# The relative bias as contiguous 6 KB rows, and x loaded as two blocks of rows, in a streamed transformer layer on 8 cores

## The chip, the cores and the metric

The kernel runs on all 8 cores of one Trainium2 chip. The cores do not exchange data. The metric is the device time in microseconds of the slowest core; each execution gives one such time. Engines are named as in the profile: PE (matmul) with PEld (its weight loads), DVE, ACT, POOL, and SP, which here only issues transfers.

## The reference, cut to what matters

One layer over a sequence of 256 tokens with 2,048 channels, float32:

```
h  = rms(x) * g
proj = h @ w_in                    # q, k, v of branches a and b, three inputs of branch c
A: chunked attention, 16 heads of 128, own chunk of 64 and the 8 before,
   s = q.k * scale + rel_bias[head, clip(query - key, -128, 128) + 128]
B: differential attention, 8 heads, block-causal mask, no bias
C: gated causal convolution of width 3
x  = x + (gA*A + gB*B + gC*C) @ w_o,   g* = sigmoid(h @ w_gate + b_gate)
x  = x + relu(rms(x) @ w_mlp1)^2 @ w_mlp2
```

For a query row t of a chunk and a key column in a window of 256 keys whose last 64 are the chunk itself, the distance is t + 192 - key. For the first 64 key columns it is at least 129, so the bias there is the clipped value, the same for every query and key of a head.

## The kernel before

Each core takes one chunk of 64 tokens (4 chunks) and one of two parts (it matters only for the last product), and computes from a window of 256 rows `xw`: the chunk and the 192 rows before it, zeros where there are none. The window has NB = 2 blocks of 128 rows. Every core reads nearly all the weights: 304 tiles of 128 x 2048 float32 (1 MB), laid out by the host in the order of use, go through a ring `raw` of RING = 8 slots (lines 333 to 355). SP issues them in order; from the ninth on it first waits (line 309 or 307) until PE, or for key tiles DVE's split, has finished with the slot. All transfers stand in SP's one queue.

The order of work follows the weights. Four pair stages (`PAIRS`) of 16 steps each compute keys for the whole window (line 391 to 393, three products each of weights and rows split in a high and a low part, by ACT at line 703 and DVE at line 961) and a product of the chunk's own rows (line 366) in turn; a pair stage takes 24 tiles. Behind the second stands the stream c_g, behind the fourth x_c, both with an additional product for the halo rows (line 380). Then come the other streams of `SOLO`: g_c, v_b, b_g, v_a, o, up and down.

Around the change:

- SP loads `first` (identity, gains, taps), then x in four transfers of 512 columns for both blocks (line 338), then weights. Behind weight tile ("own", 0, 3) go the constants, behind ("own", 0, 9) the gate biases and `copy_own_x` (line 324, from x in SBUF to x_own), behind ("own", 1, 9) `load_rel` (line 330).
- PE turns x (`turn_x`, line 404), two column tiles of 128 at a time with both blocks; every second one waits for the next quarter of x. ACT (`x_high`, line 712) and DVE (`x_low`, lines 974 and 977) make hT and own_h from it. ACT's `x_squares` (line 722) reads a block of x at steps 5 and 7 of the first pair.
- `load_rel` writes rel [128, 8 heads, 256], which lies in `wide`: partition h*64 + t holds the bias of query t for heads of half h, as a run of 256 values from the extended table rel_ext (16 rows of 384), starting one value further for each t. So it is read backwards in keys: `rel[:, m, ::-1]`.
- POOL adds the mask to rel for all keys (line 1299) in one instruction, and DVE adds rel to the scores of branch a (`biased_scores`, line 1038), one instruction for each of 8 heads, during the last four steps of the stream x_c. The row maximum, ACT's exponentials and the turned probabilities follow.

Of the kernel before, what the change touches and what calls it, by code (L numbers as in the profile page):

```python
# [25 lines left out]
CHUNK, HD, P = 64, 128, 128  # L26
WINDOW, CORES = 256, 8
# [43 lines left out]
def build_trunk(nc, t):  # L71
# [7 lines left out]
    N = 512  # L79
    KT = D // P  # L80
    NB = WINDOW // P
    MH = HALF // HD
    BH = MH // 2
    EXT = t["rel_ext"].shape[1]
    EPS = 1e-6
    SCALE = HD ** -0.5
    LAMBDA_INIT = 0.8 - 0.6 * math.exp(-0.3 * 0)
# [21 lines left out]
    with ctx:  # L109
# [3 lines left out]
        def sem(name):  # L113
            return ctx.enter_context(nc.semaphore(name))
# [40 lines left out]
        def columns(array, widths):  # L155
            ends = np.cumsum(widths)
            return [array[:, end - width:end] for width, end in zip(widths, ends)]

        ident, gains_norm, gains, pick, lam_cols, tap_cols = columns(first, [P, 2 * KT, 4, 2, 4, 3 * KT])
        tap = tap_cols.rearrange("p (j m h) -> p j m h", j=3, h=2)  # L160
        norm_g = gains_norm.rearrange("p (i k) -> p i k", i=2)
        half_rows, pair_sum, ones, mask, sub_g = columns(consts, [P, CHUNK, CHUNK, WINDOW, 2 * HD])
# [2 lines left out]
                      for a in (hT_hi, hT_lo))  # L165
        pT_hi, pT_lo = (a[:, :, :].rearrange("p a n -> p (a n)").rearrange("p (m b q) -> p m b q", b=NB, q=P)
                        for a in (w_hi, w_lo))
        rel = wide[:, 0:2, :].rearrange("p a (m k) -> p (a m) k", k=WINDOW)
        mix, y = keys[:, 0, :], keys[:, 1, :]
        bias_rows = wide[:, 2, :]  # L170
        convT, termT = (wide[:, i, :].rearrange("p (m h c) -> p m h c", m=MH, h=2) for i in range(2))
# [27 lines left out]

        raw_full = [sem(f"raw_full{i}") for i in range(RING)]  # L200
        last_full = sem("last_full")
        x_in = [sem(f"x_in{i}") for i in range(4)]
        first_in, consts_in = sem("first_in"), sem("consts_in")
        gateb_in, x_own_in, rel_in = sem("gateb_in"), sem("x_own_in"), sem("rel_in")
        stored = sem("stored")
# [43 lines left out]
        def bank_of(name, i):  # L249
            return side[:, SIDE.index((name, i)) % 2, :]  # L250
# [50 lines left out]
        @block.sync  # L301
        def _(sp):
            def wait_for_slot(n):

                kind, i, k = LOADS[n - RING]
                if kind == "keys":
                    sp.wait_ge(*split_done(i, 2 * k + 1))
                else:
                    sp.wait_ge(*consumed(kind, i, k))

            def row_pair(ap, i):
                return ap[i * ROW_STEP:i * ROW_STEP + 2, :]

            def load_gate_biases():
                for g in range(3):
                    sp.dma_start(row_pair(bias_rows, g),
                                 t["b_gate"][0, g * D:(g + 1) * D].rearrange("(h n) -> h n", h=2)) \
                        .then_inc(gateb_in, 16)

            def copy_own_x():  # L320
                for i in range(4):
                    sp.wait_ge(x_in[i], 16)
                for h in range(2):
                    sp.dma_start(x_own[h * CHUNK:(h + 1) * CHUNK, :], x[CHUNK:P, NB - 1, h * HALF:(h + 1) * HALF]) \
                        .then_inc(x_own_in, 16)

            def load_rel():

                for h in range(2):
                    sp.dma_start(rel[h * CHUNK:(h + 1) * CHUNK, :, :],  # L330
                                 bass.AP(t["rel_ext"].tensor, h * MH * EXT + CHUNK + 1,
                                         [[1, CHUNK], [EXT, MH], [1, WINDOW]])).then_inc(rel_in, 16)

            xw = t["xw"].rearrange("(b p) d -> p b d", p=P)
            sp.dma_start(first[:, :], t["first"]).then_inc(first_in, 16)
            for i in range(4):
                cols = slice(i * N, (i + 1) * N)
                sp.dma_start(x[:, :, cols], xw[:, :, cols]).then_inc(x_in[i], 16)
            for n, at in enumerate(LOADS):
                if n >= RING:  # L340
                    wait_for_slot(n)
                rows, slot, full = weights[n * P:(n + 1) * P, :], raw[:, n % RING, :], raw_full[n % RING]
                if n < len(LOADS) - 1:
                    sp.dma_start(slot, rows).then_inc(full, 16)  # L344
                else:

                    sp.dma_start(slot[:, 0:HALF], rows[:, 0:HALF]).then_inc(full, 16)
                    sp.dma_start(slot[:, HALF:D], rows[:, HALF:D]).then_inc(last_full, 16)
                if at == ("own", 0, 3):
                    sp.dma_start(consts[:, :], t["consts"]).then_inc(consts_in, 16)  # L350
                elif at == ("own", 0, 9):
                    load_gate_biases()
                    copy_own_x()
                elif at == ("own", 1, 9):
                    load_rel()
            sp.wait_ge(result_done, 1)
            sp.dma_start(t["out"], result).then_inc(stored, 16)
            sp.wait_ge(stored, 16)

        @block.tensor  # L360
        def _(pe):
# [43 lines left out]
                done.then_inc(side_full[n % 2], 1)  # L405

            def turn_x(i):
                if i % 2 == 0:
                    pe.wait_ge(x_in[i // 2], 16)
                turn("xT", i, [x[:, b, k * P:(k + 1) * P] for k in (2 * i, 2 * i + 1) for b in range(NB)])  # L410

            def own_rows():
# [282 lines left out]
        def _(act):  # L695
# [18 lines left out]
                done.then_inc(x_hi, 1)  # L714

            def x_squares(b):
                if b == 0:
                    for i in range(4):
                        act.wait_ge(x_in[i], 16)
                else:  # L720
                    act.wait_ge(ssx_done, 1)
                nc.scalar.activation(scratch, x[:, b, :], ACT.Square, accum_out=ss_x[:, b:b + 1]) \
                    .then_inc(ssx_done, 1)
# [231 lines left out]
        def _(dve):  # L955
# [72 lines left out]
            def biased_scores(br, i):  # L1028
                name = "scores_" + br
                if i == 0:  # L1030
                    dve.wait_ge(rq_done, "ba".index(br) + 1)
                    if br == "a":
                        dve.wait_ge(rel_ready, 1)
                dve.wait_ge(*full_of(name, i))
                for j in range(2):
                    m = 2 * i + j
                    add = rel[:, m, ::-1] if br == "a" else mask[:, :]
                    done = nc.vector.scalar_tensor_tensor(
                        out=s[:, m, :], in0=bank_of(name, i)[:, j * WINDOW:(j + 1) * WINDOW],
                        scalar=r_q[:, m:m + 1], in1=add, op0=MUL, op1=ADD)  # L1040
                done.then_inc(read_of(name, i)[0], 1)

            def row_max(br):
# [219 lines left out]
        @block.gpsimd  # L1263
        def _(pool):
            nc.gpsimd.memset(neg_half[:, :], -0.5).then_inc(half_set, 1)
            pool.wait_ge(half_set, 1)

            def rsqrt(dst, src, n, wait, count, done):
                pool.wait_ge(wait, count)
                nc.gpsimd.tensor_tensor(dst[:, :], src[:, :], neg_half[:, 0:n], ALU.pow).then_inc(done, 1)  # L1270

            def convolve():

                for i in (2, 3):
                    pool.wait_ge(*read_of("scores_a", i))
                for name, i in (("uT", 0), ("uT", 1), ("uhT", 0)):
                    pool.wait_ge(*read_of(name, i))

                def tapped(dst, back):
                    scale = tap[:, 2 - back, :, :].unsqueeze(3).to_broadcast([P, MH, 2, CHUNK])  # L1280
                    return nc.gpsimd.tensor_tensor(dst, uT[:, :, :, 2 - back:2 - back + CHUNK], scale, MUL)

                tapped(convT, 0).then_inc(conv, 1)
                for back in (1, 2):
                    if back == 2:
                        pool.wait_ge(conv, 3)
                    tapped(termT, back).then_inc(conv, 1)
                    pool.wait_ge(conv, 2 * back)
                    nc.gpsimd.tensor_tensor(convT, convT, termT, ADD).then_inc(conv, 1)

            rsqrt(r_x, ms_x, NB, msx_done, 1, rx_done)
            for branch_no in range(2):
                rsqrt(r_k, ms_k, NB * MH, msk_done, 2 * branch_no + 1, rk_done)
                rsqrt(r_q, ms_q, MH, msq_done, branch_no + 1, rq_done)
                rsqrt(r_k, ms_k, NB * MH, msk_done, 2 * branch_no + 2, rk_done)
                if branch_no == 0:
                    pool.wait_ge(rel_in, 32)
                    pool.wait_ge(consts_in, 16)
                    nc.gpsimd.tensor_tensor(rel, rel, mask[:, ::-1].unsqueeze(1).to_broadcast([P, MH, WINDOW]), ADD) \
                        .then_inc(rel_ready, 1)  # L1300
            convolve()
            rsqrt(r_b, ms_b, BH, msb_done, 1, rb_done)
            rsqrt(r_1, ms_1, 1, *read_of("ss1", 0), r1_done)


def first_columns(norm_gains, gains, lam, taps, part):

    pick = np.repeat(np.eye(2, dtype=np.float32)[part:part + 1], P, 0)
    return np.concatenate([np.eye(P, dtype=np.float32), norm_gains, gains, pick, lam, taps], 1)


def constants(mask, sub_g):
# [102 lines left out]
```

## Time and profile before

| | |
|---|---|
| median of 3 runs | 986.34 us (986.05 to 1077.74) |
| the profiled execution | 987.16 us |
| its span on the slowest core, core 5 | 985.6 us |
| spans of the other cores | 976.2 to 982.1 us |
| PE busy in the span | 838.0 us (85%) |
| DVE, ACT, POOL busy | 156.4, 199.0, 33.3 us |
| the transfer queue of SP | 323.25 MB, 97.8% of the 16 DMA engines' span |

The profile is one execution. Its page shows the slowest core; the trace holds all eight. A busy PE is one with matmuls in flight, and the busy share of the DMA engines does not say how fast they move; that is the GB/s beside it.

### The profile page before, as it was taken

To read this page: it belongs to the slowest core of one execution; us is meant where nothing else is said; L and a number is where in the kernel's file an instruction comes from. 1 tells how busy PE (TensorE), PEld (TensorE's weight loads), DVE (VectorE), ACT (ScalarE), POOL (GpSimd) and SP (SyncE) were. 2 spreads that over 40 slices of the span, in tenths; PEclk is the share of its full clock that TensorE was granted. 3 is DMA by queue.
4 is the path that set the end of the run, shared out by engine and by line. 5 is a ranking of instruction groups with operands and counts; after the bars stand their busy time and mean duration, and the time that the engine had idled before them with its cause. 6 is when DMAs were issued, how large, how long until landed. Compare 5 with 4: busy or idle time off the path is not lost.

```text
span 985.6 us, 11089 instructions; the slowest of 8 cores (976.2 to 985.6 us)
## 1 busy us (share of the span) xinstructions
PE 838.0 (85%) x4300; PEld 410.5 (42%) x4300; DVE 156.4 (16%) x208; ACT 199.0 (20%) x444; POOL 33.3 (3%) x20
## 2 busy tenths in 40 slices
PE   3999998999999999999999999987666667665666
PEld 1656565434556565234555458462112122121121
DVE  2242321203332213112111112011000000000000
ACT  2241732422425523512121011000000000000000
POOL 0000100200000100100040000000000000000000
PEclk9999999999999999999999999999999999999999
DMA  8999999999999999889999999999999999999996
GB/s 270 335 318 339 339 290 346 342 342 326 339 341 340 335 332 330 280 277 322 343 342 337 334 343 332 338 342 336 341 339 341 341 330 346 340 339 337 345 338 214
DMA packets 46719, 323.96 MB, mean 329 GB/s; under 512 B 5062, under 2 KB 6214, under 8 KB 7884
## 3 DMA queue, kind: packets, MB, share of 16 engines
q1 hardware_dynamic: 46668, 323.25, 97.8%
q8 instruction: 36, 0.59, 0.2%
q14 instruction: 15, 0.12, 0.0%
HBM read 322.44 MB, written 0.26 MB: 327 GB/s over the span
## 4 chain that ended last, share of the span: by engine, by line
PE 48%; DMA 48%; SPq 2%; ACT 1%; issue 1%; DVE 0%; ACTq 0%; DVEq 0%
DMA raw<-weights_dram 48%; PE acc_own L366 16%; PE acc_win L366 6%; PE acc_win L494 4%; PE acc_win L391 4%; PE acc_win L392 3%; PE acc_win L393 3%; PE acc_win L380 3%; PE side L478 2%; PE side L479 2%; PE side L480 2%; PE side L404 1%; SPq L344 1%; PE side L452 1%; PE side L505 1%
## 5 line engine op out<-in xcount | busy, mean ns | idle before, releaser
L366 PE MATMUL acc_own<-raw,own_h 128*64 128x512 f32 x896 | 212.8, 610 | 14.8 <-DMA raw<-weights_dram 11.8
L366 PE MATMUL acc_win<-raw,kT 128*64 128x512 f32 x512 | 125.9, 609 | 65.7 <-DMA raw<-weights_dram 65.2
L366 PEld LDWEIGHTS acc_own<-raw,own_h 128*64 128x64 f32 x896 | 60.7, 138 | 131.8 <-issue 130.1
L961 DVE TENSOR_TENSOR w_lo<-raw,w_hi 128x1024 fp32r<-128x1024 f32 x64 | 77.9, 1225 | 220.4 <-ACT w_hi L703 207.5
L703 ACT ACTIVATE w_hi<-raw 128x1024 fp32r<-128x1024 f32 x64 | 67.0, 1055 | 191.3 <-DMA raw<-weights_dram 113.3
L391 PE MATMUL acc_win<-w_hi,hT_hi 128*128 128x512 f32 x256 | 103.5, 404 | 0.0
L392 PE MATMUL acc_win<-w_hi,hT_lo 128*128 128x512 f32 x256 | 100.0, 390 | 0.0
L393 PE MATMUL acc_win<-w_lo,hT_hi 128*128 128x512 f32 x256 | 99.9, 390 | 0.0
L366 PEld LDWEIGHTS acc_win<-raw,kT 128*64 128x64 f32 x512 | 36.5, 137 | 149.5 <-issue 149.5
L366 PE MATMUL acc_own<-raw,kT 128*64 128x512 f32 x256 | 62.0, 601 | 37.7 <-DMA raw<-weights_dram 37.7
L366 PE MATMUL acc_win<-raw,own_h 128*64 128x512 f32 x256 | 60.2, 610 | 6.7 <-DMA raw<-weights_dram 4.6
L391 PEld LDWEIGHTS acc_win<-w_hi,hT_hi 128*128 128x128 f32 x256 | 48.1, 188 | 35.9 <-issue 26.8
L393 PEld LDWEIGHTS acc_win<-w_lo,hT_hi 128*128 128x128 f32 x256 | 48.0, 188 | 10.4
L392 PEld LDWEIGHTS acc_win<-w_hi,hT_lo 128*128 128x128 f32 x256 | 48.2, 188 | 9.0
L366 PEld LDWEIGHTS acc_own<-raw,kT 128*64 128x64 f32 x256 | 18.3, 136 | 80.1 <-issue 80.1
L1261 DVE TENSOR_TENSOR kT<-acc_win,kT 128x512 f32<-128x512 f32 x1 | 0.7, 692 | 286.6 <-PE acc_win L366 286.6
L478 PE MATMUL side<-w_hi,hT_hi 128*128 128x512 f32 x96 | 40.0, 417 | 0.0
L479 PE MATMUL side<-w_hi,hT_lo 128*128 128x512 f32 x96 | 37.7, 392 | 0.0
L480 PE MATMUL side<-w_lo,hT_hi 128*128 128x512 f32 x96 | 37.4, 389 | 0.0
L366 PEld LDWEIGHTS acc_win<-raw,own_h 128*64 128x64 f32 x256 | 18.0, 139 | 42.3 <-issue 42.3
L380 PE MATMUL acc_win<-raw,own_h 128*32 128x512 f32 x256 | 30.8, 598 | 0.0
L478 PEld LDWEIGHTS side<-w_hi,hT_hi 128*128 128x128 f32 x96 | 18.0, 187 | 19.9 <-issue 16.7
(135 smaller groups left out, 497.3 us busy)
## 6 DMA issues: line engine op xcount, KB each, us to landing
raw<-weights_dram SPq DMA_DIRECT2D x303, 1024.0 KB, 21.1
x<-xw_dram SPq DMA_DIRECT2D x4, 512.0 KB, 9.1
wide<-rel_ext_dram SPq DMA_DIRECT2D x2, 512.0 KB, 21.1
raw<-weights_dram SPq DMA_DIRECT2D x2, 512.0 KB, 19.9
x_own<-x SPq DMA_DIRECT2D x2, 256.0 KB, 19.7
consts<-consts_dram SPq DMA_DIRECT2D x1, 384.0 KB, 22.8
out_dram<-kT SPq DMA_DIRECT2D x1, 256.0 KB, 2.6
first<-first_dram SPq DMA_DIRECT2D x1, 109.0 KB, 2.2
```

The lines of the kernel that those rows point to most:

```text
L344: sp.dma_start(slot, rows).then_inc(full, 16)
L366: done = nc.tensor.matmul(acc[h * CHUNK:(h + 1) * CHUNK, c * N:(c + 1) * N], stationary, moving[:, (h * cols + c) * N:(h * cols + c + 1) * N],
L380: done = nc.tensor.matmul(acc_halo[name][j * HALO:(j + 1) * HALO, :], own_h[:, k, 0:HALO], moving[:, j * N:(j + 1) * N], start=(k == 0), s ...
L391: nc.tensor.matmul(o, hT_hi[:, k, tokens], w_hi[:, r, cols], start=(k == 0), stop=False)
L392: nc.tensor.matmul(o, hT_lo[:, k, tokens], w_hi[:, r, cols], start=False, stop=False)
L393: done = nc.tensor.matmul(o, hT_hi[:, k, tokens], w_lo[:, r, cols], start=False, stop=(k == KT - 1))
L478: nc.tensor.matmul(o, h_hi[:, b, tile], pT_hi[:, heads, b, :], start=(b == 0), stop=False)
L479: nc.tensor.matmul(o, h_lo[:, b, tile], pT_hi[:, heads, b, :], start=False, stop=False)
L480: done = nc.tensor.matmul(o, h_hi[:, b, tile], pT_lo[:, heads, b, :], start=False, stop=(b == NB - 1))
L494: done = nc.tensor.matmul(acc[h * CHUNK:(h + 1) * CHUNK, m * width:(m + 1) * width], mixed(k)[:, (2 * m + h) * CHUNK:(2 * m + h + 1) * CHU ...
L703: nc.scalar.activation(w_hi[:, n % SPLIT, :], raw[:, slot_of("keys", i, k // 2), (k % 2) * HALF:(k % 2 + 1) * HALF], ACT.Copy).then_inc(sp ...
L961: nc.vector.tensor_tensor(w_lo[:, n % SPLIT, :], raw[:, slot_of("keys", i, k // 2), (k % 2) * HALF:(k % 2 + 1) * HALF], w_hi[:, n % SPLIT, ...
```

## The change

The host now lays out the bias of branch a itself. For the 192 nearer key columns it writes `rel_near`, one row of 8 x 192 values (6 KB) for each of the 128 partitions, in the order of the keys. For the 64 farthest columns, where the distance is clipped, it adds one column for each of the 8 heads of a partition to `first`. The core loads rel_near in one transfer, at the same place of SP's order; POOL adds the mask in one instruction for the near part, and makes the far part from mask and column in a second. DVE adds the bias of a head in two instructions (64 and 192 columns), so 16 in place of 8. Apart from this x is loaded as two transfers of 128 whole rows (8 KB) in place of four of 512 columns (2 KB a row and block); PE's first transpose waits for both.

```diff
+        rel_flat = wide[:, 0:2, :].rearrange("p a n -> p (a n)")
+        rel_near = rel_flat[:, 0:MH * NEAR].rearrange("p (m k) -> p m k", m=MH)
+        rel_far = rel_flat[:, MH * NEAR:MH * WINDOW].rearrange("p (m k) -> p m k", m=MH)
...
             def copy_own_x():
-                for i in range(4):
-                    sp.wait_ge(x_in[i], 16)
+                sp.wait_ge(x_in[NB - 1], 16)
...
             def load_rel():
-                for h in range(2):
-                    sp.dma_start(rel[h * CHUNK:(h + 1) * CHUNK, :, :],
-                                 bass.AP(t["rel_ext"].tensor, h * MH * EXT + CHUNK + 1,
-                                         [[1, CHUNK], [EXT, MH], [1, WINDOW]])).then_inc(rel_in, 16)
+                sp.dma_start(rel_flat[:, 0:MH * NEAR], t["rel_near"]).then_inc(rel_in, 16)
...
-            for i in range(4):
-                cols = slice(i * N, (i + 1) * N)
-                sp.dma_start(x[:, :, cols], xw[:, :, cols]).then_inc(x_in[i], 16)
+            for b in range(NB):
+                sp.dma_start(x[:, b, :], xw[:, b, :]).then_inc(x_in[b], 16)
...
             def turn_x(i):
-                if i % 2 == 0:
-                    pe.wait_ge(x_in[i // 2], 16)
+                if i == 0:
+                    for b in range(NB):
+                        pe.wait_ge(x_in[b], 16)
...
-                    add = rel[:, m, ::-1] if br == "a" else mask[:, :]
-                    done = nc.vector.scalar_tensor_tensor(
-                        out=s[:, m, :], in0=bank_of(name, i)[:, j * WINDOW:(j + 1) * WINDOW],
-                        scalar=r_q[:, m:m + 1], in1=add, op0=MUL, op1=ADD)
+                    parts = ((0, CHUNK, rel_far[:, m, :]), (CHUNK, WINDOW, rel_near[:, m, :])) if br == "a" \
+                        else ((0, WINDOW, mask[:, :]),)
+                    for lo, hi, add in parts:
+                        done = nc.vector.scalar_tensor_tensor(
+                            out=s[:, m, lo:hi], in0=bank_of(name, i)[:, j * WINDOW + lo:j * WINDOW + hi],
+                            scalar=r_q[:, m:m + 1], in1=add, op0=MUL, op1=ADD)
...
-                    nc.gpsimd.tensor_tensor(rel, rel, mask[:, ::-1].unsqueeze(1).to_broadcast([P, MH, WINDOW]), ADD) \
+                    nc.gpsimd.tensor_tensor(rel_near, rel_near,
+                                            mask[:, CHUNK:WINDOW].unsqueeze(1).to_broadcast([P, MH, NEAR]), ADD) \
+                        .then_inc(rel_ready, 1)
+                    nc.gpsimd.tensor_tensor(rel_far, mask[:, 0:CHUNK].unsqueeze(1).to_broadcast([P, MH, CHUNK]),
+                                            far_bias.unsqueeze(2).to_broadcast([P, MH, CHUNK]), ADD) \
                         .then_inc(rel_ready, 1)
...
+def near_bias(rel):
+    t, key = np.arange(CHUNK)[:, None], np.arange(CHUNK, WINDOW)[None, :]
+    far = rel.shape[1] // 2
+    near = rel[:, np.minimum(t + WINDOW - CHUNK - key, far) + far]
+    return near.reshape(2, rel.shape[0] // 2, CHUNK, WINDOW - CHUNK).transpose(0, 2, 1, 3).reshape(P, -1)
...
-        "rel_ext": np.pad(rel, ((0, 0), (0, 3 * P - rel.shape[1])), mode="edge"),
+        "rel_near": near_bias(rel),
...
+    far_bias = np.repeat(rel[:, -1].reshape(2, -1), CHUNK, 0)
```

## Rows read from the trace of the kernel before

**Rows 1.** The page, slices of the span, core 5; then its count of packets
```profile
DMA  8999999999999999889999999999999999999996
GB/s 270 335 318 339 339 290 346 342 342 326 339 341 340 335 332 330 280 277 322 343 342 337 334 343 332 338 342 336 341 339 341 341 330 346 340 339 337 345 338 214
DMA packets 46719, 323.96 MB, mean 329 GB/s; under 512 B 5062, under 2 KB 6214, under 8 KB 7884
```
**Rows 2.** Windows, core 5: stretch, busy PE, PEld, DVE, ACT, POOL, clock, DMA, GB/s
```profile
395.00:430.00 35.00, 33.11 (x180) 9.50 (x172) 4.79 (x3) 16.79 (x42) 2.90 (x1) 0.95 0.83 265
700.00:970.00 270.00, 173.43 (x722) 52.37 (x720) 0.00 (x0) 9.23 (x12) 0.00 (x0) 0.99 1.00 339
```
**Rows 3.** Line 380 on PE, core 5, then core 1: ns, first and last start
```profile
L380 PE MATMUL acc_win<-raw,own_h x256: 592/592/617, 188.3 to 445.9; 128*32 128x512 f32 x128
...
L380 PE MATMUL acc_win<-raw,own_h x256: 592/592/617, 187.0 to 444.1; 128*32 128x512 f32 x128
```
**Rows 4.** Spans and granted clock of the cores
```profile
core 1: 982.1 us, clock 0.997
...
core 5: 985.6 us, clock 0.993
```
**Rows 5.** Waits of PE for weights, 100 to 445 us, core 5, then 1: us, times, longest
```profile
PE acc_own L366 <- DMA raw<-weights_dram: 3.3, 2, 3.1
...
PE acc_own L366 <- DMA raw<-weights_dram: 0.3, 1, 0.3
```
**Rows 6.** Timeline of PE, core 5: start, us, what [idle before it, and releaser]
```profile
8.78 1.94 PE L404 MATMUL side<-first,x 128*128 128x128 f32 x8 [8.78 <-DMA x<-xw_dram]
...
15.97 3.68 PE L366 MATMUL acc_own<-raw,own_h 128*64 128x512 f32 x8 [1.22 <-DMA raw<-weights_dram]
22.33 1.94 PE L366 MATMUL acc_own<-raw,own_h 128*64 128x512 f32 x8 [2.68 <-DMA raw<-weights_dram]
...
73.39 1.94 PE L366 MATMUL acc_own<-raw,own_h 128*64 128x512 f32 x8 [1.10 <-DMA raw<-weights_dram]
...
151.57 1.94 PE L366 MATMUL acc_own<-raw,own_h 128*64 128x512 f32 x8
156.58 3.46 PE L366 MATMUL acc_own<-raw,own_h 128*64 128x512 f32 x8 [3.07 <-DMA raw<-weights_dram]
```
**Rows 7.** Windows where the bias lands, core 5 (two rows), then core 1
```profile
135.00:145.00 10.00, 10.00 (x50) 6.44 (x48) 2.45 (x2) 3.27 (x4) 0.00 (x0) 1.00 1.05 221
135.00:160.00 25.00, 21.93 (x95) 12.71 (x93) 4.90 (x4) 5.85 (x7) 0.00 (x0) 0.94 1.02 296
...
135.00:145.00 10.00, 10.00 (x50) 6.42 (x48) 2.29 (x3) 3.10 (x5) 0.00 (x0) 1.00 1.05 233
```
**Rows 8.** Timeline of SP behind the bias load, core 5
```profile
125.57 12.34 SPq L344 DMA_DIRECT2D raw<-weights_dram  x3
```
**Rows 9.** The page, DMA issues: count, KB each, median us to landing
```profile
raw<-weights_dram SPq DMA_DIRECT2D x303, 1024.0 KB, 21.1
```
**Rows 10.** Windows of the start, cores 5, 1 and 0 in this order
```profile
3.00:15.00 12.00, 3.02 (x12) 2.28 (x12) 2.56 (x8) 2.85 (x5) 0.00 (x0) 1.00 0.97 277
...
3.00:15.00 12.00, 3.03 (x12) 2.28 (x12) 2.56 (x8) 2.85 (x5) 0.00 (x0) 1.00 0.96 245
...
3.00:15.00 12.00, 3.02 (x12) 2.28 (x12) 2.56 (x8) 2.85 (x5) 0.00 (x0) 1.00 1.02 299
```
**Rows 11.** Line 1038 on DVE, core 5, branch b then a: ns, starts
```profile
L1038 DVE SCALAR_TENSOR_TENSOR s<-side,r_q,consts x8: 473/479/484, 221.2 to 231.4; 128x256 f32<-128x256 f32 x8
L1038 DVE SCALAR_TENSOR_TENSOR s<-side,r_q,wide x8: 474/480/484, 433.3 to 443.4; 128x256 f32<-128x256 f32 x8
```
**Rows 12.** Timelines of POOL and DVE, core 5
```profile
194.63 4.55 POOL L1299 TENSOR_TENSOR wide<-wide,consts 128x2048 f32<-128x2048 f32 x1
...
440.44 0.88 DVE L1038 SCALAR_TENSOR_TENSOR s<-side,r_q,wide 128x256 f32<-128x256 f32 x2 [3.71 <-PE side L452]
...
459.68 0.75 DVE L1025 TENSOR_SCALAR x<-side,first 128x512 f32<-128x512 f32 x1 [5.78 <-PE side L480]
```

More of the change, by code:

```diff
@@ L83, in build_trunk @@
     BH = MH // 2
-    EXT = t["rel_ext"].shape[1]
+    NEAR = WINDOW - CHUNK
     EPS = 1e-6
@@ L157, in columns @@
             return [array[:, end - width:end] for width, end in zip(widths, ends)]
-        ident, gains_norm, gains, pick, lam_cols, tap_cols = columns(first, [P, 2 * KT, 4, 2, 4, 3 * KT])
+        ident, gains_norm, gains, pick, lam_cols, tap_cols, far_bias = columns(
+            first, [P, 2 * KT, 4, 2, 4, 3 * KT, MH])
         tap = tap_cols.rearrange("p (j m h) -> p j m h", j=3, h=2)
@@ L167, in build_trunk @@
                         for a in (w_hi, w_lo))
-        rel = wide[:, 0:2, :].rearrange("p a (m k) -> p (a m) k", k=WINDOW)
+        rel_flat = wide[:, 0:2, :].rearrange("p a n -> p (a n)")
+        rel_near = rel_flat[:, 0:MH * NEAR].rearrange("p (m k) -> p m k", m=MH)
+        rel_far = rel_flat[:, MH * NEAR:MH * WINDOW].rearrange("p (m k) -> p m k", m=MH)
         mix, y = keys[:, 0, :], keys[:, 1, :]
@@ L201, in build_trunk @@
         last_full = sem("last_full")
-        x_in = [sem(f"x_in{i}") for i in range(4)]
+        x_in = [sem(f"x_in{b}") for b in range(NB)]
         first_in, consts_in = sem("first_in"), sem("consts_in")
@@ L716, in x_squares @@
             def x_squares(b):
[L717 to L720, printed above, removed]
+                act.wait_ge(x_in[b], 16)
+                if b > 0:
                     act.wait_ge(ssx_done, 1)
@@ L1032, in biased_scores @@
                     if br == "a":
-                        dve.wait_ge(rel_ready, 1)
+                        dve.wait_ge(rel_ready, 2)
                 dve.wait_ge(*full_of(name, i))
@@ L1296, in _ @@
                 if branch_no == 0:
-                    pool.wait_ge(rel_in, 32)
+                    pool.wait_ge(rel_in, 16)
                     pool.wait_ge(consts_in, 16)
-                    nc.gpsimd.tensor_tensor(rel, rel, mask[:, ::-1].unsqueeze(1).to_broadcast([P, MH, WINDOW]), ADD) \
+                    nc.gpsimd.tensor_tensor(rel_near, rel_near,
[3 more added lines that the diff above has]
+                                            far_bias.unsqueeze(2).to_broadcast([P, MH, CHUNK]), ADD) \
                         .then_inc(rel_ready, 1)
@@ L1303, in _, with first_columns @@
             rsqrt(r_1, ms_1, 1, *read_of("ss1", 0), r1_done)
-def first_columns(norm_gains, gains, lam, taps, part):
+def near_bias(rel):
[3 more added lines that the diff above has]
+    return near.reshape(2, rel.shape[0] // 2, CHUNK, WINDOW - CHUNK).transpose(0, 2, 1, 3).reshape(P, -1)
+def first_columns(norm_gains, gains, lam, taps, far_bias, part):
     pick = np.repeat(np.eye(2, dtype=np.float32)[part:part + 1], P, 0)
-    return np.concatenate([np.eye(P, dtype=np.float32), norm_gains, gains, pick, lam, taps], 1)
+    return np.concatenate([np.eye(P, dtype=np.float32), norm_gains, gains, pick, lam, taps, far_bias], 1)
 def constants(mask, sub_g):
@@ L1401 @@
             "weights": weights[part],
-            "first": first_columns(norm_gains, gains, lam, taps, part),
+            "first": first_columns(norm_gains, gains, lam, taps, far_bias, part),
             "consts": constants(np.where(key + (chunk + 1) * CHUNK < WINDOW, NEG, 0.0).astype(np.float32),
```

## The prediction

> **What bounds the kernel now.** First I read the slices of the page, for the engine that is never idle: the DMA engines' busy share is 9 tenths in nearly every slice, with three weak places in the rate, slice 0 (270 GB/s), slice 5 (290) and slices 16 and 17 (280, 277) [rows 1]. 324 MB at the 339 GB/s of the long undisturbed stretch 700 to 970 us [rows 2] is 956 us of a span of 985.6, so some 30 us are lost, and the question is which loss this change touches and whether it comes back.
>
> Second, the windows around slices 16 and 17. From 395 to 430 us the DMA share falls to 0.83, while PE is busy 33.1 of 35 us [rows 2]. There all eight ring slots are full and SP waits for PE to free one. So in this place PE sets the time, and everything behind it hangs on when PE gets through. The last halo matmul (L380, the end of that stage) starts at 445.9 us on core 5 and 444.1 on core 1 [rows 3]; their spans are 985.6 and 982.1 [rows 4]. The differences are 539.7 and 538.0: behind the stage each core needs nearly the same time for its stream. The kernel's time is thus (PE's end of the front part) + 538 or so.
>
> Third, what PE waits for in the front part. A load of 1.049 MB is 3.1 us at 339 GB/s, and in the pair stages PE needs about as long for it, for it hardly ever waits for one: from 100 to 445 us core 5 waits 3.3 us in all for weights, 3.1 of it once; core 1 waits 0.3 us [rows 5]. The one wait of core 5 is at 153.5 us, before the matmuls of 156.58 [rows 6], just behind the relative bias transfer. This is the key to the case: a DMA saving ahead of 395 us is worth only what PE waited for it.
>
> **Relative bias load, from two transfers to one.** Before, rel is read as 2 x 64 rows x 8 heads = 1,024 packets of 1 KB, 1.049 MB. After, it is 128 rows of 6 KB (8 heads x 192 keys x 4 B), 0.786 MB; "first" grows by 8 columns, 4 KB, which is nothing. The rate over 135 to 145 us is 221 GB/s, and over 135 to 160, with the rebound, 296 [rows 7]. Against 339 that is 25 x 43 / 339 = 3.2 us lost to short rows; the 0.262 MB not read are 0.8 us more. Bounds: if 6 KB rows ran no better than 1 KB ones, 0.8 us stays; if they run like the weights' 8 KB rows, 4.0 us. I take 4.0, since 6 KB is nearest to 8 KB. On SP the three issues of weights behind it held the queue for 12.34 us [rows 8], which eases too; but that is hidden, because about 21 us of loads are queued (a load's median time to landing [rows 9]).
>
> The Trainium skill speaks against this part: "DMA: Bandwidth & Descriptors", Specifications, has a row with 512 B as the least transfer for line rate, so that 1 KB rows would already be at it. By that only the bytes would count, 0.8 us instead of 4.0. The 221 GB/s say otherwise here, unless something other than row length makes the dip (a rival below).
>
> What PE gets back of the 4.0 us: on core 5 it can use 3.07 us of waiting plus the slow clock behind it. The eight matmuls at 156.58 took 3.46 us, eight alike at 151.57 took 1.94 [rows 6], and the granted clock of 135 to 160 us is 0.94 [rows 7]: behind 3 us in which PE stood idle, the clock fell from 2.4 to 1.2 GHz for a while. That is 3.07 + 1.52 = 4.6 us to recover, DMA gives 4.0, so 3.9 to 4.0 us: take 3.9. Core 1 recovers only its 0.3 us [rows 5]; the rest turns into more ring-full time at 395 to 430 us.
>
> **x as two blocks of rows.** Before: four transfers, 1,024 packets of 2 KB. After: two, 256 packets of 8 KB, same 2.1 MB. From 3 to 15 us the rates are 277 GB/s (core 5), 245 (core 1), 299 (core 0) [rows 10]. Against 339 the loss is 12 x 62 / 339 = 2.2 us, 3.3 and 1.4. Since core 0 does 299 with the same 2 KB rows, row length is not all of it. Bounds: 0 (the rate is a matter of starting) and the whole 2.2 or 3.3. I take the middle way, that every core gets to core 0's level: 0.8 us on core 5, 1.9 on core 1. These pass to PE in full, since the matmuls at 22.33 us waited 2.68 us for weights and those at 73.39 another 1.10 [rows 6].
>
> The price: PE's first transposes now wait for all of x. On core 5 the first piece let PE begin at 8.78 us, and the first weight matmuls began at 15.97 after 1.22 us of waiting for DMA [rows 6]. Between x and these matmuls lie thus 5.97 us of transposes, ACT and DVE work. With the 2.2 MB of "first" and x at today's 277 or 245 GB/s from 3 us on, x is in at 10.9 or 12.0 us, and the first weight matmuls start at 16.9 or 18.0. They take 3.68 us, and the next are due at 22.33, so that a start up to 18.65 costs nothing: the wait of 2.68 us hides it. With that cover gone each later microsecond is one of PE's, up to 1.10 us of which the wait at 73.39 swallows. Cost taken: nothing. ACT's squares and SP's copy of x_own wait for blocks that landed long before.
>
> **DVE and POOL.** Eight DVE additions of 256 columns, 480 ns each [rows 11], become eight of 192 and eight of 64. Bounds: 0 more if time goes by columns; 480 x 8 = 3.8 us if each took as long as now. I take some 0.15 us a head, 1.2 in all, as most of an instruction goes by its columns. DVE waits up to 3.71 us for PE ahead of two such heads [rows 12], so only the last two are late, by 0.3 us (at the bound 1 us). Behind it stand the row maximum, the x_c output, ACT's exponentials and the y_b reads, on which PE's next y_b product waits; before its read of 459.68 DVE idles 5.78 us waiting for PE [rows 12], so that lateness is covered (uncovered it would cost those 0.3 us). The reversed read goes away; the branch b, which read forward, took the same 479 ns, so it gives nothing [rows 11]. POOL's 4.55 us addition at 194.63 [rows 12] becomes two of 1,536 and 512 columns, even doubled done by 204 us and read at 433. Nothing.
>
> **The sum** in the profiled execution: core 5: 985.6 - 3.9 - 0.8 = 980.9. Core 1: 982.1 - 0.3 - 1.9 = 979.9. The slowest is 980.9, down 4.7 us. The profiled execution took 987.16, 1.56 more than its span; the median of the runs is 986.34, 0.8 below it. I carry the difference over: 986.34 - 4.7 = **981.6 us**, own range 980.4 to 983.6.
>
> **Rivals.**
> - *The saving is absorbed by PE.* If the slowest core is one like core 1, without a DMA wait behind rel, and x gains little, then only 0.3 to 1.5 us are left: 985.3. For it: the 0.3 us of core 1, and a DMA that stands idle at 395 us anyway. Against it: core 5 is the slowest by 3.5 us just because it waited.
> - *Everything counts.* rel 4.0 and x 2.7 us in full (between 2.2 and 3.3), the slowest core being bound by DMA ahead of 395 us: 986.34 - 6.7 = 979.6. Against it: the waits of [rows 5].
> - *The dip is not from row length* but from where and how the rows start (each begins 4 B behind the one before, heads 1.5 KB apart) or from both cores of a pair reading at once, and x's slow start is only starting: the bytes alone, 0.8 us, so 985.5. The dip sits exactly where rel lands, on cores 1 and 5 alike (233 and 221 GB/s [rows 7]); if the starts make it, the new contiguous layout cures them too. By the row of 512 B cited above from the Trainium skill's "DMA: Bandwidth & Descriptors" the time would be this one as well.
> - *Slower: PE starts too late.* With x complete only at a time X, the first matmuls start at X + 5.97, and PE is behind for good once this exceeds what it waited: 1.22 + 2.68 + 1.10 us up to 100 us and 3.9 behind rel, so X over 8.78 + 8.9 = 17.7 us. At X = 20 the time is 2.3 us longer, 988.6. That needs 2.2 MB at 150 GB/s or less from 3 us on, where the slowest start shown has 245 [rows 10].
>
> **How the numbers follow.** Forecast 0.52, absorbed 0.22, everything 0.12, not row length 0.08, slower 0.06. The range 979.5 to 985.6 takes in the first four and leaves out the slower case and some scatter. All cases lie within 2% (20 us, about what a measurement of this kernel can tell from no change), so same 0.97, faster 0.015, slower 0.015.
>
> **What would show it.** In the profile after: the 135 to 145 us window at over 320 GB/s; no DMA wait of PE near 153 us on any core, and eight matmuls there at 1.94 us; DMA share at 395 to 430 us lower than before; the halo stage's end 2 to 5 us earlier on core 5, nearly unmoved on core 1 but for x; the tail still 538 to 540 us; 3 to 15 us at 299 GB/s or better on every core. Wrong if the dip stays, if the tail changes, if the first weight matmuls slip behind 20 us, or if halo ends move without a wait having been there.

## The result, and the profile after

| | before | changed |
|---|---|---|
| median of 15 runs | 987.54 us | 982.41 us |
| ratio of the times | | 0.9943, interval 0.9931 to 0.9956 |
| spans of the eight cores in the profiled execution | 976.2 to 985.6, mean 981.2 | 974.4 to 978.5, mean 976.6 |
| start of the last halo matmul, mean of the cores | 443.1 us | 438.1 us |
| span less that start | 537.0 to 539.7 us | 537.0 to 539.6 us |

The kernel became 0.57% faster by the ratio; the medians differ by 5.1 us, where the forecast was 4.7 us. Executions above 1,040 us, in which some cores had a lower clock, count in the medians but not in the ratio; without them the medians are 986.27 and 982.09 us. The gain is all in the front part: the halo stage ends 5.0 us earlier in the mean and the tail is as long as it was (538.1 us in the mean before, 538.5 after).

The page of the changed kernel, core 3, slices and count of packets (it answers to [rows 1]), then the spans of three cores ([rows 4]):

```profile
DMA  8999999999999999899999999999999999999996
GB/s 280 339 321 338 344 343 331 338 340 347 328 342 337 341 334 324 254 321 331 343 334 339 332 344 339 327 341 342 341 341 342 338 341 337 343 338 339 340 339 219
DMA packets 45007, 323.70 MB, mean 331 GB/s; under 512 B 5014, under 2 KB 5142, under 8 KB 5916
```
```profile
core 1: 977.0 us, clock 0.991
...
core 3: 978.5 us, clock 0.965
...
core 5: 974.4 us, clock 0.995
```

Slice 5 has gone from 290 to 343 GB/s. Slices 16 and 17, where SP waits for slots, are still weak. Core 5, the slowest before, is now the fastest: which core is last is largely a draw, and the mean of the eight says more than one core.

Windows of the changed kernel, core 5 (four rows) and core 1 (one row). They answer to [rows 10], [rows 7] and [rows 2]; the last column is GB/s, the one before it the DMA share:

```profile
3.00:15.00 12.00, 1.94 (x8) 1.57 (x8) 0.29 (x2) 2.52 (x5) 0.00 (x0) 1.00 0.97 307
...
135.00:145.00 10.00, 10.00 (x49) 6.30 (x48) 2.45 (x2) 3.27 (x4) 0.00 (x0) 1.00 1.00 340
135.00:160.00 25.00, 25.00 (x117) 16.58 (x116) 6.12 (x5) 7.51 (x9) 0.00 (x0) 1.00 1.01 336
395.00:430.00 35.00, 33.11 (x202) 10.24 (x194) 3.85 (x9) 10.35 (x23) 0.00 (x0) 1.00 0.86 285
...
3.00:15.00 12.00, 1.94 (x8) 1.57 (x8) 0.00 (x0) 1.97 (x3) 0.00 (x0) 1.00 0.95 289
```

The dip where the bias lands is gone, 221 GB/s has become 340, and on all eight cores it is 338 to 344. PE is busy for all of the 25 us from 135 us on, at the full granted clock. The start is better on the slow core 1 (245 to 289) and by 30 on core 5.

The halo stage on cores 5 and 1 ([rows 3]), and PE's timeline on core 5 ([rows 6]):

```profile
L378 PE MATMUL acc_win<-raw,own_h x256: 592/592/617, 182.4 to 437.1; 128*32 128x512 f32 x128
...
L378 PE MATMUL acc_win<-raw,own_h x256: 592/592/617, 182.7 to 437.4; 128*32 128x512 f32 x128
```
```profile
11.30 1.94 PE L402 MATMUL side<-first,x 128*128 128x128 f32 x8 [11.30 <-DMA x<-xw_dram]
...
17.20 3.68 PE L364 MATMUL acc_own<-raw,own_h 128*64 128x512 f32 x8
21.22 2.18 PE L364 MATMUL acc_own<-raw,own_h 128*64 128x512 f32 x8 [0.34 <-DMA raw<-weights_dram]
...
150.65 3.65 PE L364 MATMUL acc_own<-raw,own_h 128*64 128x512 f32 x16
```

Before, 188.3 and 187.0 us were the first starts of that line and 445.9 and 444.1 the last. So core 5 is 5.9 us earlier by the first halo product and 8.8 by the last; core 1 is 4.3 and 6.7 earlier. At 150.65 sixteen matmuls run in 3.65 us, where eight took 3.46 before. On core 5 PE's first transposes begin 2.5 us later, the first weight matmuls 1.2 us later (15.97 to 17.20; in the mean of the eight cores 2.1 us, 16.2 to 18.3), and of the 2.68 us wait behind them 0.34 is left.

What PE waits for from 100 to 445 us, first core 5 changed, then core 1 changed, then core 1 before (us in total, times, longest; [rows 5] showed only the waits for weights):

```profile
PE side L402 <- ACT keys L772: 1.9, 1, 1.9
PE acc_own L364 <- ACT u L740: 1.5, 1, 1.5
PE acc_own L364 <- ACT q L736: 0.8, 1, 0.8
```
```profile
PE acc_own L364 <- ACT q L736: 0.6, 1, 0.6
```
```profile
PE acc_own L366 <- ACT q L739: 2.0, 2, 1.5
```

No wait for weights is left, on any of the eight cores. And one that was put down to ACT has shrunk too: 2.0 to 0.6 us on core 1. ACT reads the accumulator between its splits of key tiles, and for those it had itself waited for weights. ACT on core 1, two rows before, then the split at the same place in the changed kernel:

```profile
308.62 1.06 ACT L703 ACTIVATE w_hi<-raw 128x1024 fp32r<-128x1024 f32 x1 [7.44 <-DMA raw<-weights_dram]
309.58 1.10 ACT L739 ACTIVATE q<-acc_own,r_own 128x1024 f32<-128x1024 f32 x1
...
301.71 1.06 ACT L702 ACTIVATE w_hi<-raw 128x1024 fp32r<-128x1024 f32 x1 [5.47 <-PE acc_win L391]
```

Before, PE waited 1.5 us for that read of q, up to 310.96 us. In the changed kernel the split no longer waits for weights, and PE's wait there is gone.

DVE on core 3 of the changed kernel, the line that answers to [rows 11], and two rows of its timeline that answer to [rows 12]:

```profile
L1037 DVE SCALAR_TENSOR_TENSOR s<-side,r_q,wide x16: 274/346/410, 426.9 to 437.4; 128x64 f32<-128x64 f32 x8, 128x192 f32<-128x192 f32 x8
```
```profile
434.10 1.13 DVE L1037 SCALAR_TENSOR_TENSOR s<-side,r_q,wide 128x64 f32<-128x64 f32 x4 [3.46 <-PE side L451]
...
453.30 0.75 DVE L1022 TENSOR_SCALAR x<-side,first 128x512 f32<-128x512 f32 x1 [5.78 <-PE side L479]
```

Two heads take 1.13 us in place of 0.88, and the idle time before the later read is 5.78 us as it was: hidden.

### The profile page after: what moved, and what is told of

It is laid out like the page before. It is cut to its first block, busy times and chain, and to the rows that moved or that the text cites. A ratio compares the mean times of both kernels' runs of the same rounds, so it can differ in the third digit from the quotient of the medians.

```text
span 978.5 us, 11088 instructions; the slowest of 8 cores (974.4 to 978.5 us)
## 1 busy us (share of the span) xinstructions
PE 853.7 (87%) x4300; PEld 412.6 (42%) x4300; DVE 157.7 (16%) x216; ACT 199.6 (20%) x444; POOL 33.2 (3%) x21
## 4 chain that ended last, share of the span: by engine, by line
PE 59%; DMA 39%; ACT 1%; issue 1%; DVE 0%; SPq 0%; ACTq 0%; DVEq 0%
DMA raw<-weights_dram 38%; PE acc_own L364 20%; PE acc_win L364 6%; PE acc_win L389 6%; PE acc_win L390 5%; PE acc_win L391 5%; PE acc_win L493 3%; PE acc_win L378 3%; PE side L477 2%; PE side L478 2%; PE side L479 2%; PE side L402 2%; DMA x<-xw_dram 1%; PE side L451 1%; PE side L504 1%
## 5 line engine op out<-in xcount | busy, mean ns | idle before, releaser
L364 PE MATMUL acc_own<-raw,own_h 128*64 128x512 f32 x896 | 210.0, 604 | 6.8 <-DMA raw<-weights_dram 5.2
L364 PE MATMUL acc_win<-raw,kT 128*64 128x512 f32 x512 | 136.6, 655 | 54.6 <-DMA raw<-weights_dram 54.1
L364 PE MATMUL acc_own<-raw,kT 128*64 128x512 f32 x256 | 68.3, 654 | 31.1 <-DMA raw<-weights_dram 30.9
```

Of the source, the lines that this page charges most:

```text
L364: done = nc.tensor.matmul(acc[h * CHUNK:(h + 1) * CHUNK, c * N:(c + 1) * N], stationary, moving[:, (h * cols + c) * N:(h * cols + c + 1) * N],
```

## The experiments

Ratios are to the kernel before, run on the same chip beside each. "Halo end" is the start of the last halo matmul and, like the rates, a mean over the eight cores' windows or rows in the profiled execution; one such execution can differ from the next by a microsecond. no_rel and x_late rest on four executions and less_pe_after on three, the others on eight or more. These three share the executions of the kernel before, and no_rel, whose halo end is that of the changed kernel, has 0.9928: differences of 0.0015 among them and to the changed kernel mean nothing.

| run | ratio, interval | halo end | 3 to 15 us | 135 to 145 us |
|---|---|---|---|---|
| before | | 443.1 | 271 GB/s | 225 GB/s |
| changed | 0.9943, 0.9931 to 0.9956 | 438.1 | 285 | 341 |
| rel_only | 0.9970, 0.9958 to 0.9982 | 440.7 | 255 | 345 |
| x_only | 0.9974, 0.9963 to 0.9985 | 442.4 | 289 | 214 |
| rel_8k | 0.9994, 0.9979 to 1.0008 | 443.6 | 258 | 228 |
| rel_1k_apart | 1.0008, 0.9992 to 1.0023 | 443.4 | 268 | 218 |
| no_rel | 0.9928, 0.9909 to 0.9947 | 438.2 | 281 | 341 |
| less_pe_after | 0.9910, 0.9887 to 0.9934 | 437.8 | 281 | 342 |
| less_pe_before | 0.9989, 0.9966 to 1.0011 | 443.2 | 266 | 212 |
| x_late | 0.9925, 0.9904 to 0.9945 | 439.3 | 281 | 341 |

### Each part alone

`rel_only` is the changed kernel with x loaded as before:

```diff
-            for b in range(NB):
-                sp.dma_start(x[:, b, :], xw[:, b, :]).then_inc(x_in[b], 16)
+            for i in range(4):
+                cols = slice(i * N, (i + 1) * N)
+                sp.dma_start(x[:, :, cols], xw[:, :, cols]).then_inc(x_in[i], 16)
```

> Only the bias layout of the change; x is loaded as before in four transfers of 2 KB rows. Theory F (PE sets the end of the front part, the tail is 538 us, so a DMA saving is worth what PE waited for it): the window 135 to 145 us goes from 221 to about 340 GB/s, no PE wait for weights from 100 to 445 us, the halo stage (last L380-like matmul, mean over cores 443.1 before) ends 2 to 3 us earlier in the mean, because the cores waited 0.3 to 3.3 us there, the slowest span falls by 3 to 4 us: 983.5 to 984.5 against 987.5, ratio 0.996 to 0.997. Rival D (every microsecond of DMA counts): all cores fall by 4.0 us, ratio 0.9959 or less. Rival L (row length is not the cause of the dip): the dip stays, 0.8 us.

Measured: ratio 0.9970, halo end 2.4 us earlier, no wait for weights at 140 to 175 us, the window at 345 GB/s. Rival D's 0.9959 lies just inside the interval's edge, so the time alone does not exclude it. The dip is gone, but this run changes the rows, the bytes and the number of transfers together, so it does not yet say which of them did it.

`x_only` is the reverse, the kernel before with x in two blocks:

> Only x in two transfers of whole rows; the bias as before. Theory F: the start costs DMA 1 to 2 us less on the cores that were slow (245 GB/s in 3 to 15 us to about 290), PE's first transposes begin at 11 to 13.5 us in place of 8.8, and the halo stage ends 1 to 2.5 us earlier in the mean; the dip and the PE wait at 150 us stay: 985.5 to 986.5, ratio 0.998 to 0.999. Rival S (the start is only starting, x's rows give nothing): ratio 1.000, halo ends unmoved. Rival late (PE's later start costs): 1 us slower, ratio 1.001.

Measured: 0.9974, in the middle more than expected, though the expected 0.998 lies within the interval; the halo end is 0.7 us earlier, less than the 1 to 2.5 us expected. The product of the two ratios is 0.9944, against 0.9943 for both together: the two parts add up, and they are of about the same size. The rates of the start agree in sign over all runs: the five profiles with x in four pieces have 271, 255, 258, 268 and 266 GB/s in 3 to 15 us, the five with blocks 285, 289, 281, 281 and 281. The difference of 20 GB/s is 12 x 20 / 339 = 0.7 us, less than the 2.6 us of the ratio (1.5 to 3.7 by its interval). The other two kernels that differ in x alone, rel_only and changed, have halo ends 2.6 us apart.

PE's rows show a second effect of x in two blocks. From 20 to 83 us PE idles 3.4 to 3.7 us, in the mean of the cores, in the five kernels with four pieces, and 0.6 to 2.5 us in the five with blocks. The granted clock of that stretch is 0.97 on 22 of the 40 cores with four pieces and 1.00 on all 40 with blocks. Core 1 before, then core 1 changed:

```profile
20.00:32.00 12.00, 9.14 (x32) 5.12 (x31) 4.17 (x7) 3.79 (x5) 0.00 (x0) 0.86 0.99 338
...
20.00:32.00 12.00, 11.64 (x52) 6.42 (x50) 5.62 (x10) 3.79 (x7) 0.00 (x0) 1.00 1.01 335
```

Before, PE waited 2.86 us for weights up to 23.55 us and then ran for a while at the lower level, 12 x 0.14 = 1.7 us of full clock lost; changed, the wait is 0.36 us and the clock stays. So part of what x gives is a shorter wait and a clock that stays behind it. How the 2.6 us divide between the rate and this, no run here separates.

### Is it the length of the rows?

`rel_8k` is the kernel before, with the host writing all 256 keys of 8 heads in one row of 8 KB for each partition. The two transfers of 64 partitions stay:

```diff
                 for h in range(2):
                     sp.dma_start(rel[h * CHUNK:(h + 1) * CHUNK, :, :],
-                                 bass.AP(t["rel_ext"].tensor, h * MH * EXT + CHUNK + 1,
-                                         [[1, CHUNK], [EXT, MH], [1, WINDOW]])).then_inc(rel_in, 16)
+                                 t["rel_rows"][h * CHUNK:(h + 1) * CHUNK, :]
+                                 .rearrange("p (m k) -> p m k", m=MH)).then_inc(rel_in, 16)
```

> Kernel before with the bias laid out by the host as 128 rows of 8 KB (all 256 keys, same order of keys, same 1.049 MB, same two transfers); DVE and POOL as before. If row length and layout make the dip, 135 to 145 us runs at about 340 GB/s and the time is that of the bias change alone within 0.8 us: ratio 0.996 to 0.9975. If it were the bytes, DVE or POOL that bring the gain, the ratio is 0.999 to 1.000.

`rel_1k_apart` has the same 1,024 rows of 1 KB as before, but each an own aligned kilobyte (`"(m p) k -> p m k"`):

> Kernel before with the bias still in 1,024 rows of 1 KB, but each row an aligned 1 KB of its own in memory, none overlapping another, neighbours in a contiguous block. If the length of the rows makes the dip, it stays at 220 to 240 GB/s in 135 to 145 us and the ratio is 0.999 to 1.001. If the starts 4 B apart and the overlap make it (as the Trainium skill's page DMA: Bandwidth & Descriptors has it with 512 B enough for line rate), the window is at 320 GB/s or more and the ratio is that of the 8 KB rows.

The page's count of packets and the window 135 to 145 us on core 5, for rel_8k, then rel_1k_apart, then the window of rel_only:

```profile
DMA packets 45823, 323.96 MB, mean 328 GB/s; under 512 B 5062, under 2 KB 5190, under 8 KB 6860
...
135.00:145.00 10.00, 10.00 (x50) 6.41 (x48) 2.45 (x2) 3.10 (x4) 0.00 (x0) 1.00 1.02 223
```
```profile
DMA packets 46719, 323.96 MB, mean 329 GB/s; under 512 B 5062, under 2 KB 6214, under 8 KB 7884
...
135.00:145.00 10.00, 10.00 (x50) 6.41 (x48) 2.45 (x2) 3.27 (x4) 0.00 (x0) 1.00 1.06 226
```
```profile
135.00:145.00 10.00, 10.00 (x49) 6.25 (x48) 2.45 (x2) 3.10 (x5) 0.00 (x0) 1.00 1.00 339
```

The first expectation fell, and the second had only two causes to choose from, row length and the starts 4 B apart; it is neither. In rel_8k the packets under 2 KB have fallen by 6214 - 5190 = 1,024, so the bias does move in 128 packets of 8 KB; yet the dip is as deep (223 GB/s, 228 in the mean) and the time unchanged, 0.9994. Neither the length of the rows nor the starts 4 B apart make it. Between rel_8k and rel_only three things are left: one transfer of 128 partitions in place of two of 64, rows of 6 KB in place of 8, and a quarter fewer bytes. The weights run at 339 GB/s in rows of 8 KB, so the length is no candidate, and fewer bytes shorten a dip but do not fill it. The weights are also many transfers one behind the other without a dip, so the mere number is none either. What remains is the transfer over half the partitions.

The kernel before holds a second case, a weaker one. x_own is also copied in two transfers of 64 partitions (rows of 4 KB), but from SBUF to SBUF, both times out of partitions 64 to 127. The constants come in one transfer of 128 (rows of 3 KB). Windows of the kernel before, core 5, where the constants land (issued at 10.26 us, some 22.8 us to landing) and where x_own lands (issued at 43.8 us, 19.7 us):

```profile
30.00:35.00 5.00, 5.00 (x25) 2.15 (x24) 3.62 (x6) 1.79 (x3) 0.00 (x0) 1.00 1.01 344
60.00:65.00 5.00, 4.86 (x23) 1.85 (x22) 3.12 (x10) 2.42 (x5) 0.00 (x0) 1.00 1.00 228
65.00:70.00 5.00, 5.00 (x24) 4.08 (x24) 0.00 (x0) 0.00 (x0) 0.00 (x0) 1.00 1.04 392
```

No dip for the 3 KB rows over 128 partitions; 228 GB/s, then a rebound, for 4 KB rows over 64. The busy share is 1.0 in both: the DMA engines are all occupied and move two thirds of what they could. The Trainium skill, "SBUF — State Buffer", section "Door 1: The DMA port swizzle", states a limit that would do this: partitions 0 to 63 reach only the 8 even of 16 ports, 64 to 127 only the 8 odd ones. With the 436 GB/s that the page gives for all 16, an estimate for half of them is 218 GB/s; the traces' 221, 223, 226 and 228 lie beside it.

The direction fits, the size does not. By that estimate the bias's 1.049 MB would take 4.8 us in place of 3.1, a loss of 1.7 us, but 3.2 us were lost in 135 to 160 us. Ten microseconds at 225 GB/s move 2.2 MB, twice the bias, so the weights around it are slowed too, and why is not shown. The one experiment that changes this alone, rel_8k as a single transfer of 128 partitions, was not run, so that half the partitions make the dip is found by exclusion, with x_own beside it, and is not shown by itself.

### Does PE or DMA set the front part?

`no_rel` is the changed kernel without the load:

```diff
-                sp.dma_start(rel_flat[:, 0:MH * NEAR], t["rel_near"]).then_inc(rel_in, 16)
+                pass
...
-                    nc.gpsimd.tensor_tensor(rel_near, rel_near,
-                                            mask[:, CHUNK:WINDOW].unsqueeze(1).to_broadcast([P, MH, NEAR]), ADD) \
+                    nc.gpsimd.tensor_tensor(rel_near, mask[:, CHUNK:WINDOW].unsqueeze(1).to_broadcast([P, MH, NEAR]),
+                                            far_bias.unsqueeze(2).to_broadcast([P, MH, NEAR]), ADD) \
```

> The changed kernel without the bias load at all: POOL makes the near part from the mask and the column of the clipped keys, so the bias of the near keys is not the reference's. 0.79 MB less, 2.3 us of DMA time. Theory F: PE had no wait for weights left from 83 to 445 us, so the halo ends don't move (mean 438.1) and the time is that of the changed kernel, 982.4, within 0.5 us (ratio to before 0.994 to 0.995); the DMA share at 395 to 430 us falls further by 2.3 of 35 us. Rival D: 2.3 us faster, 980.1, ratio 0.992.

The halo end stays, 438.2 against 438.1: 2.3 us of DMA removed there bring PE nothing more. The time's interval (0.9909 to 0.9947) holds both theories' values. The DMA share at 395 to 430 us is 0.91 in the mean, 0.88 in the changed kernel; it was expected to fall, and did not.

`less_pe_after` and `less_pe_before` leave out 14 of 16 halo products of the stream c_g, in the changed kernel and in the one before:

```diff
-                            halo_step(name, k - 1).then_inc(own_done, 1)
-                            halo_step(name, k).then_inc(own_done, 1)
+                            if name == "c_g":
+                                if k in (1, KT - 1):
+                                    done = halo_step(name, 0 if k == 1 else k)
+                                done.then_inc(own_done, 2)
+                            else: ...
```

> The changed kernel with 14 of the 16 halo products of the stream c_g left out (56 matmuls, 13 us of PE; the halo's values are not the reference's). Theory F: PE was the bound up to 445 us and DMA stood still there for about 0.13 of 35 us, 4 to 5 us, plus what it lost up to 450; with PE 13 us shorter the DMA is never idle at 395 to 430 us and the time falls by what DMA stood still, 4 to 7 us: 975.5 to 978.5, ratio 0.988 to 0.991. Rival D (DMA bound throughout): no change from 982.4, ratio 0.995.

> The kernel before with the same 14 halo products left out. Now DMA is the bound in the front, so theory F expects the whole DMA saving to show between this kernel and the changed one with the same omission: 4.0 us of the bias and 1 to 2 of x, 5 to 6 us, and a mean over the cores' spans that differs by as much. If the change's gain were something of PE, DVE or the order, the two would differ by the 4.6 us of the mean spans or less.

PE's waits from 175 to 235 us on core 0 of less_pe_after, its halo line, and its window 395 to 430 us:

```profile
PE acc_own L364 <- DMA raw<-weights_dram: 7.8, 10, 2.9
```
```profile
L378 PE MATMUL acc_win<-raw,own_h x144: 592/592/617, 181.7 to 435.0; 128*32 128x512 f32 x144
```
```profile
395.00:430.00 35.00, 33.11 (x202) 10.67 (x200) 2.71 (x10) 10.35 (x23) 0.00 (x0) 1.00 0.87 304
```

The first expectation fell by the halo ends. 13 us less of PE moved the halo end by only 0.3 us in the mean (437.8 against 438.1), and the ring-full time stayed (share 0.87 here, 0.88 in the mean). PE now waits 7.8 to 8.9 us for weights during c_g. So PE is not the bound from 83 to 445 us: up to about 310 us PE and DMA arrive almost together, and either one shortened alone runs into the other; only behind that, in the last pair stage and x_c, PE falls behind and the ring fills. That last part is inferred from the unchanged share; a kernel with PE shortened there was not run. The ratio speaks more for the expectation: 0.9910 (0.9887 to 0.9934) lies at the edge of the expected 0.988 to 0.991 and excludes the rival's 0.995. But it rests on three executions, and no_rel beside it has 0.9928. In the kernel before the same omission moved the halo end by nothing either (443.2 against 443.1) and the time by nothing clear (0.9989).

The second expectation held, with a little more than was expected. With PE out of the way the halo ends are 443.2 and 437.8, 5.4 us apart, the mean spans 981.9 and 975.6, 6.2 us apart (5 to 6 expected). The two full kernels differ by 5.0 and 4.6 us. Taken alone that would leave up to 1.6 us absorbed by PE. But the packets say that the DMA's own lead differed as much: by 165 us the changed kernel has moved 54.02 MB in the mean of the cores and the one before 52.68; with the 0.26 MB that need not be read that is 1.60 MB, 4.7 us at 339 GB/s. For the pair without the halo products it is 54.10, 52.28 and 6.1 us. So in both pairs about the whole DMA lead shows in the halo end.

`x_late` issues the second block of x behind the first weight tile:

> The changed kernel with the second block of x issued behind the first weight tile, so that x is complete 3.1 us later; all else as it is. PE's first weight matmuls then begin at 21 to 23 us in place of 18 to 20. Theory F: PE has little wait left to swallow that (0.3 to 3 us between 20 and 100 us, differing by core), so the halo stage ends 1 to 2.5 us later in the mean and the time is 1 to 2.5 us longer than 982.4: 983.5 to 985, ratio 0.996 to 0.9975. Rival: the ring's queue hides it, ratio 0.9943 as without.

The timeline of PE on core 3 of x_late:

```profile
15.92 1.94 PE L403 MATMUL side<-first,x 128*128 128x128 f32 x8 [15.92 <-DMA x<-xw_dram]
```

On this core x is complete 3.2 us later than in the changed kernel (12.70). The halo end moves by 1.2 us in the mean, within the 1 to 2.5 expected. The time does not show it: 0.9925 (0.9904 to 0.9945), an interval that takes in 0.9943 and excludes the expected 0.9960 or more. The price of a late start is thus small, and smaller than expected in the time.

## Why the prediction was right, and where not

The time, 982.41 us, lies in the range of 979.5 to 985.6, 0.8 above the predicted 981.6. Several steps below that number failed, and that the sum came out is in part luck: it was added up for core 5, 4.7 us, while core 5's span fell by 11.2 us, core 1's by 5.1 (2.2 forecast) and the mean of the eight by 4.6.

- **"A DMA saving ahead of 395 us is worth only what PE waited for it"**, called the key to the case, failed. It rests on PE setting the time at 395 to 430 us. The DMA lead of 4.7 us at 165 us came out as 5.0 us at the halo end, while PE had waited for weights only 1.9 us in the mean of the cores (0.3 to 3.3), and 13 us less of PE moved the halo end by 0.3 us. For the bias alone it is open: rel_only gained 2.4 us at the halo end and 3.0 us by its ratio (1.8 to 4.1), which suits both what PE waited and the 4.0 us.
- **The tail of 538 us** held: 537.0 to 539.6 on all cores after. Over the cores of all ten profiles it is 533.1 to 542.2, so on a single core it hides an effect of 5 us, and only means over the cores carry one.
- **"3.2 us lost to short rows"**: the size of the loss was right (the window rose from 221 to 340 GB/s, 25 x 40 / 339 = 2.9 us on core 5 by 336 against 296), its cause was wrong. Rows of 8 KB in the old two transfers lose as much. The bound "if they run like the weights' 8 KB rows" chose the right price by a wrong likeness; the forecast came true because the change also made one transfer of 128 partitions of two of 64, as far as the exclusion above goes. The rival *the dip is not from row length* was right in its name. But it looked for the cause in starts, in pairs of cores, and gave 985.5 us on the belief that then nothing would be cured; the changed layout cured it by the way it is transferred.
- **The weighing of the 512 B row** ("DMA: Bandwidth & Descriptors" of the Trainium skill, Specifications) was decided against the page too early. The runs agree with it so far as rows of 1 and 8 KB dip alike, 218 and 228 GB/s.
- **What PE gets back behind rel**: on core 5 the 3.07 us wait and the slow clock both vanished. Between 83 us and the first halo product core 5 gained 4.7 us (83.03 to 81.83, a gain of 1.2; then 188.3 to 182.4, a gain of 5.9) where 3.9 was said. At the last halo product it is 8.8 us, outside the 2 to 5 that were to show it.
- **"Core 1 recovers only its 0.3 us"** failed, and with it "nearly unmoved on core 1". It gained 6.7 us by the halo end, and a halo end that moves without a wait having been there was the prediction's own sign of being wrong. The start gave 3.2 us of it by 85 us (85.47 to 82.31), with the wait and the slow clock of 20 to 32 us, where 1.9 was said. Another 1.5 us is lateness of DMA that reached PE through ACT at 310 us, and it was not counted since that wait did not name the DMA. So the rival *absorbed* falls, and the truth is near the premise of *everything counts* (rel and x in full), whose sum, 979.6, was too far because it put the DMA saving at 6.7 us, where the packets show a lead of 4.7.
- **x, "every core gets to core 0's level"**, 299 GB/s: the cores have 273 to 307, mean 285, and core 0 itself fell to 278. As a rate the step was too good; as time, x_only gave 2.6 us (1.5 to 3.7), where 0.8 to 1.9 were taken. The direction was right; the clock that PE kept at 20 to 32 us was put at nothing, and the size is open between these bounds.
- **The price of waiting for all of x**: x complete at 11.3 us on core 5, 10.9 said; the first weight matmuls at 17.20, 16.9 said; hidden on core 5 as forecast. On the eight cores it is 11.3 to 13.4 us, and three of them have no wait left at 21 us. The rival *slower* did not come, and x_late shows that even 3.2 us more cost about 1.
- **DVE and POOL**: 0.13 us a head (two heads 1.13 against 0.88) where 0.15 was said, hidden as forecast; POOL's two additions took 3.46 and 1.05 us (core 3), together less than the 4.55 before.
- **"DMA share at 395 to 430 us lower than before"** failed: 0.85 before, 0.88 after, in the mean of the cores.

## What to carry to other kernels

Where a load can go over all 128 partitions at once, do not split it by halves of them: with two transfers of 64 partitions one behind the other the queue moved 221 to 228 GB/s here, and 340 with one of 128, with the DMA engines "busy" all the while, and longer rows did not help. Read a dip in GB/s at full busy share as a question about the shape of the transfer, and change one property at a time. And before a DMA saving is written off as absorbed, count the waits of the engines between DMA and PE as well, for PE's own list names only the last link. Count the granted clock behind each wait as well: a wait that is shortened can give back more than its own length.

## What was not expected of the hardware

- A bias of 1.049 MB in 1,024 packets of 1 KB or in 128 of 8 KB cost the stream about the same: 218 to 228 GB/s in the mean over ten microseconds, twice the time in which the bias alone would pass at that rate.
- Starts 4 B apart, overlapping, cost nothing against aligned rows: 225 and 218 GB/s.
- Behind each dip the rate rebounds over the level of the weights: 392 GB/s at 65 to 70 us where 339 is usual.
